# Reordered first loads, two gate buffers, and a last norm whose factor is applied to tokens, in a one-core decoder step

## The edit

- Start: the first two `w_in` units are issued behind the 27 parameter rows, the constants in two parts; the parameters are turned ahead of the second half of the prompt; the squares are split between ACT and DVE over four buffers and no longer stand behind the first weight splits; the split of the second unit stands behind the first norm; `outf`'s shift rows are computed once, after the norm.
- Behind the loop: the first six sigmoids of the second gate alternate between `ex` and `gat`.
- `wcol`: its first two tiles are issued with the embedding's other early loads, some units earlier.
- End: the state rows are turned after 8 of the last 16 units. ACT multiplies x by `norm_f` alone, and PE turns tiles 0 to 7 one per unit during units 8 to 15; the rest follow behind. The sum of squares goes to three columns (tokens on partitions), and DVE and ACT scale the token rows by the factor, half rows at a time; each half is stored by itself.

```diff
+SQ_ACT, SQ_DVE = (0, 1, 4, 6), (2, 3, 5, 7)
...
+            gb_buf = (ex[:, 0:NT], gat[:])
...
+        def squares(j):
+            return (nsq + nrm)[j % 4]
...
-            sp.dma_start(cst[:], a["const"]).then_inc(cst_in, 16)
+            sp.dma_start(cst[:, 0:C_AM], a["const"][:, 0:C_AM]).then_inc(cst_in, 16)
...
-            low_start = (OFF_LOW, OFF_LOW + RW, OFF_LOW + RW + RA, OFF_LOW + RW + RA + P)
-            for u in range(2):
-                load_unit(in_columns(low_start[u]), u)
...
-            sp.wait_ge(xt_dve, 6)
+            low_start = (OFF_LOW, OFF_LOW + RW, OFF_LOW + RW + RA, OFF_LOW + RW + RA + P)
+            for u in range(2):
+                load_unit(in_columns(low_start[u]), u)
+            sp.dma_start(cst[:, C_AM:], a["const"][:, C_AM:]).then_inc(cst2_in, 16)
...
-                    sp.dma_start(gb_dram[u - 1], gat[:]).then_inc(gb_saved[(u - 1) % 2], 16)
+                    sp.dma_start(gb_dram[u - 1], gb_buf[(u - 1) % 2]).then_inc(gb_saved[(u - 1) % 2], 16)
...
             def ple_loads():
                 sp.wait_ge(cst_in, 16)
                 sp.wait_ge(unit_done, U_FFN + 7 * KT)
+                for u in range(2):
+                    col_load(u, u, False)
                 for t in range(NS):
                     sp.dma_start(ptok[t * NB:t * NB + NB, 0, :], a["p_sample"][0, :, t, :]).then_inc(ple_in, 16)
                 sp.dma_start(ptok[:, 1:3, :], a["p_prompt"][0, 0].rearrange("(u p) c -> p u c", p=P)).then_inc(ple_in, 16)
...
-                if u == 0:
-                    col_load(0, 0, False)
-                    col_load(1, 1, False)
...
+            for k in range(2):
+                cols = slice(k * D // 2, (k + 1) * D // 2)
+                for u, done in ((0, y_dve), (1, y_act)):
+                    sp.wait_ge(done, k + 1)
+                    sp.dma_start(a["o_y_p"][0, u * P:(u + 1) * P, cols], ytok[:, 1 + u, cols]).then_inc(stored, 16)
+            sp.wait_ge(y_dve, 3)
+            sp.wait_ge(y_act, 3)
             for t in range(NS):
                 sp.dma_start(a["o_y_s"][:, t, :], ytok[t * NB:t * NB + NB, 0, :]).then_inc(stored, 16)
...
+            pe.wait_ge(rows_in, 16 * ROW_LOADS)
+            for b in range(2):
+                pe.wait_ge(xt_dve, b + 1)
+                for k in range(8):
+                    cols = slice((b * 8 + k) * P, (b * 8 + k + 1) * P)
+                    done = pe.transpose(bank[b][:, k * NPAR:(k + 1) * NPAR], rows[0:NPAR, cols], cst[0:NPAR, C_ID:C_ID + NPAR])
+                done.then_inc(par_mm, 1)
...
+            for b, to in enumerate((6, 7, 2, 3)):
+                if b >= 2:
+                    pe.wait_ge(xt_act, b - 1)
...
-                pe.wait_ge(sq_ready, j + 1)
+                pe.wait_ge(sq_ready if j in SQ_ACT else sq_done, (SQ_ACT if j in SQ_ACT else SQ_DVE).index(j) + 1)
                 for h in range(2):
-                    done = mm(bank[7][:, 0:NX], ones, nsq[j % 2][:, h, 0:NX], j == 0 and h == 0, j == 7 and h == 1)
+                    done = mm(bank[7][:, 0:NX], ones, squares(j)[:, h, 0:NX], j == 0 and h == 0, j == 7 and h == 1)
                 done.then_inc(sum_mm, 1)
...
+            def to_tokens(k):
+
+                j, kc = k // 2, slice((k % 2) * P, (k % 2 + 1) * P)
+                few, many = (bank[4], bank[5]) if j % 2 == 0 else (bank[7], bank[6])
+                pe.wait_ge(fin_gain, k + 1)
+                if k == 0:
+                    pe.wait_ge(small_read, 4)
+                if j >= 2 and k % 2 == 0:
+                    pe.wait_ge(y_read, 2 * (j - 1))
+                turn(few[0:SAMP, kc], nrm[j % 2][:, k % 2, NB:NB + SAMP])
+                for u in range(2):
+                    o = NB + SAMP + u * P
+                    done = turn(many[:, u * 256 + (k % 2) * P:u * 256 + (k % 2 + 1) * P], nrm[j % 2][:, k % 2, o:o + P])
+                if k % 2:
+                    done.then_inc(y_turn, 1)
+
+            for k in range(KT // 2, KT):
+                unit_ready(U_PLE + k, scaled, 4 * KT + k - 1)
+                unit_part(k % 2, xh, xl, NB, NX, 0, 1)
+                embed(k, k % 2)
+                to_tokens(k - KT // 2)
+            for k in range(KT // 2, KT - 2):
+                to_tokens(k)
+            pe.wait_ge(scaled, 5 * KT)
+            pe.wait_ge(acc_ready, 3 * KT)
+            for u in range(3):
+                o = 0 if u == 0 else SAMP + (u - 1) * P
+                done = mm(bank[0][:, u:u + 1], acc[:, o:o + P], ones[:, 0:1], True, True)
+            done.then_inc(sum_mm, 1)
+            for k in range(KT - 2, KT):
+                to_tokens(k)
...
-            hi(0, 0, 0)
-            hi(1, 1, 0)
-
             def norm(k, width):
                 if k == 0:
-                    for j in range(8):
-                        if j >= 2:
-                            act.wait_ge(sum_mm, j - 1)
-                        act.activation(nsq[j % 2][:, :, :], rga[:, 2 * j:2 * j + 2, :], ACT.Square).then_inc(sq_ready, 1)
+                    for j in SQ_ACT:
+                        act.wait_ge(xt_dve, 5 + j // 2)
+                        act.wait_ge(xt_act, 1 + j // 2)
+                        if j >= 4:
+                            act.wait_ge(sum_mm, j - 3)
+                        act.activation(squares(j)[:, :, :], rga[:, 2 * j:2 * j + 2, :], ACT.Square).then_inc(sq_ready, 1)
+                        if j == 4:
+                            hi(0, 0, 0)
...
             norm(0, NX)
+            hi(1, 1, 0)
             norm_split(0, NX, xh)
...
-                act.wait_ge(ga_saved, 16 * KT)
-                if u:
-                    act.wait_ge(gb_saved[(u - 1) % 2], 16 * ((u - 1) // 2 + 1))
-                act.activation(gat[:], bank[u % 2][:, 0:NT], ACT.Sigmoid).then_inc(gb_ready, 1)
+                if u == 0:
+                    act.wait_ge(mixed, 3 * KT)
+                elif u == 1:
+                    act.wait_ge(ga_saved, 16 * KT)
+                else:
+                    act.wait_ge(gb_saved[u % 2], 16 * (u // 2))
...
+            for k in range(2):
+                act.wait_ge(gb_saved[k], 16 * 3)
...
+            def final_gain(k):
+                j = k // 2
+                act.wait_ge(x_done, 5 * KT + k + 1)
+                if j >= 2:
+                    act.wait_ge(y_turn, j - 1)
+                act.activation(nrm[j % 2][:, k % 2, NB:], rga[:, k, NB:], ACT.Identity, scale=par[:, k, GFIN:GFIN + 1]).then_inc(fin_gain, 1)
+
+            def tokens(j):
                 act.wait_ge(y_turn, j + 1)
-                b3 = (2, 3, 4) if j % 2 == 0 else (5, 6, 1)
+                few, many = (bank[4], bank[5]) if j % 2 == 0 else (bank[7], bank[6])
                 cols = slice(j * 256, (j + 1) * 256)
-                act.activation(ytok[0:SAMP, 0, cols], bank[b3[0]][0:SAMP, 0:256], ACT.Copy).then_inc(y_read, 1)
-                for u in range(2):
-                    act.activation(ytok[:, 1 + u, cols], bank[b3[1 + u]][:, 0:256], ACT.Copy).then_inc(y_read, 1)
+                act.activation(ytok[0:SAMP, 0, cols], few[0:SAMP, 0:256], ACT.Copy).then_inc(y_read, 1)
+                act.activation(ytok[:, 1:3, cols], many[:].rearrange("p (u c) -> p u c", u=2), ACT.Copy).then_inc(y_read, 1)
+
+            for k in range(KT // 2, KT):
+                if k >= 10 and k % 2 == 0:
+                    tokens((k - 10) // 2)
+                final_gain(k - KT // 2)
+                ple_gate(k, k % 2, k // 2)
+                if k + 2 < KT:
+                    hi(U_PLE + k + 2, k % 2, (U_PLE + k) // 2 + 1)
+            tokens(3)
+            final_gain(8)
+            final_gain(9)
+            final_gain(10)
+            final_gain(11)
+            tokens(4)
+            final_gain(12)
+            final_gain(13)
+            tokens(5)
+            final_gain(14)
+            final_gain(15)
+            norm(3, 3)
+            tokens(6)
+            tokens(7)
+            act.wait_ge(rms_inv, 4 * 4)
+            act.wait_ge(y_read, 2 * 8)
+            for k in range(2):
+                cols = slice(k * D // 2, (k + 1) * D // 2)
+                act.activation(ytok[:, 2, cols], ytok[:, 2, cols], ACT.Identity, scale=sums[:, 2:3]).then_inc(y_act, 1)
+            act.activation(ytok[0:SAMP, 0, 0:D // 2], ytok[0:SAMP, 0, 0:D // 2], ACT.Identity, scale=sums[0:SAMP, 0:1]).then_inc(y_act, 1)
...
+                dve.wait_ge(par_mm, b + 1)
+                dve.tensor_copy(par[:, 8 * b:8 * b + 8, :], bank[b][:, 0:8 * NPAR].rearrange("p (k t) -> p k t", k=8)).then_inc(xt_dve, 1)
             for b in range(4):
                 dve.wait_ge(xt_mm, 7 + b)
-                dve.tensor_copy(rga[:, 4 * b:4 * b + 4, 40 + P:NX], bank[(6, 7, 0, 1)[b]][:].rearrange("p (k t) -> p k t", k=4)).then_inc(xt_dve, 1)
-            lo(0, 0)
-            lo(1, 1)
+                dve.tensor_copy(rga[:, 4 * b:4 * b + 4, 40 + P:NX], bank[(6, 7, 2, 3)[b]][:].rearrange("p (k t) -> p k t", k=4)).then_inc(xt_dve, 1)
+            for j in SQ_DVE:
+                dve.wait_ge(xt_dve, 5 + j // 2)
```

(162 more changed lines are left out.)

26 lines of the change are left out of this document (9 added, 17 removed).

## The program it belongs to

```python
xn = rmsnorm(x, norm_mix);  P = xn @ w_in          # both branches and the two merge gates
uc = causal_conv(u);  h = rg_lru(uc)               # branch A
o_b, S_last = rwkv7(z)                             # branch B, low-rank columns wd, ad, gd
g_a, g_b = sigmoid(P[gate columns])
x = x + (g_a * ((h * gelu(gate)) @ w_rg_o) + g_b * (o_b @ w_rw_o)) @ w_o
hf = relu(rmsnorm(x, norm_ffn) @ w_up);  x = x + (hf * hf) @ w_down
x = x + sigmoid(rmsnorm(x, norm_ple) @ w_ple_gate) * (p_i @ w_ple)
y = rmsnorm(x, norm_f)     # rmsnorm(x, g) = x * rsqrt(mean(x*x) + eps) * g
```

## Where the time went without the edit

| what | value |
|---|---|
| median of three runs | 2641.2 us (2640.57 to 2642.54) |
| profiled execution, its span | 2640.9 us, 2639.0 us |
| PE busy | 2560.3 us (97%) |
| DVE, ACT busy | 1588.5 us (60%), 1122.9 us (43%) |
| PE busy and granted clock, 40 to 50 us | 1.33 + 4.57 us, 0.50 |
| the same, 1224 to 1248 us | 16.09 us, 0.91 |
| the same, 1248 to 1260 us | 12.00 us, 0.76 |
| the same, 2495 to 2520 us | 23.21 us, 0.86 |
| the same, 2600 to 2610 us | 10.00 us, 1.00 |
| DMA rate, 2630 to 2639 us, other engines idle | 259 GB/s |

### One profiled run, no edit

One profiled execution on the slowest core, in us unless ns is written; L12 is line 12 of the kernel. 1 busy time (PEld: TensorE's weight loads), 2 busy tenths in 40 slices (PEclk: granted clock), 3 DMA queues, 4 the chain that ended last, 5 costly groups with the idle time before them and its releaser, 6 DMA issues.

```text
span 2639.0 us, 58393 instructions
## 1 busy us (share of the span) xinstructions
PE 2560.3 (97%) x23356; PEld 2402.8 (91%) x23356; DVE 1588.5 (60%) x2802; ACT 1122.9 (43%) x1514; POOL 62.8 (2%) x59
## 2 busy tenths in 40 slices
PE   5999999999999999998999999999999999999997
PEld 4988888888888888887899999999999999999996
DVE  5667777776776677775444556655444444445665
ACT  3544555555444445554333333444324324323333
POOL 0000000000000000000000000000000000000000
PEclk8999999999999999999999999999999999999999
DMA  5543334334343434343466765565655655655653
GB/s 158 154 113 93 105 94 108 98 96 109 96 112 96 112 91 108 91 110 82 135 184 185 219 189 159 161 169 163 173 161 159 174 160 160 174 159 161 168 145 97
DMA packets 699658, 361.60 MB, mean 137 GB/s; under 512 B 43905, under 2 KB 698531, under 8 KB 698659
## 3 DMA queue, kind: packets, MB, share of 16 engines
q1 hardware_dynamic: 699598, 360.76, 50.3%
HBM read 346.13 MB, written 14.59 MB: 137 GB/s over the span
## 4 chain that ended last, share of the span: by engine, by line
PE 90%; DVE 5%; DMA 2%; ACT 1%; issue 1%; SPq 0%; DVEq 0%; ACTq 0%
PE bank L615 89%; DVE sd L1678 1%; PE bank L644 1%; DVE yc L1352 1%; DMA raw<-w_in 1%; DVE wl L1690 1%; DVE nrm L1352 0%; DVE bv L1352 0%; DMA gb_scratch<-gat 0%; DVE wl L1346 0%; ACT ysq L1169 0%; DVE sd L1355 0%; DMA ga_scratch<-gat 0%; DMA nsq<-ga_scratch 0%; ACT sd L1172 0%
## 5 line engine op out<-in xcount | busy, mean ns | idle before, releaser
L615 PE MATMUL bank<-xh,wh 128*128 128x288 f32 (+1 forms) x3136 | 1001.5, 319 | 15.9 <-DVE xl L1349 8.8
L615 PE MATMUL bank<-xh,wl 128*128 128x288 f32 (+1 forms) x3136 | 931.0, 297 | 1.4 <-issue 1.4
L615 PE MATMUL bank<-xl,wh 128*128 128x288 f32 (+1 forms) x3136 | 931.4, 297 | 0.0
L615 PEld LDWEIGHTS bank<-xh,wh 128*128 128x128 f32 x3136 | 592.7, 189 | 55.2 <-issue 13.6
L1346 DVE TENSOR_TENSOR wl<-raw,wh 128x2048 fp32r<-128x2048 f32 x206 | 472.0, 2291 | 233.8 <-ACT wh L1040 233.8
L615 PEld LDWEIGHTS bank<-xl,wh 128*128 128x128 f32 x3136 | 594.2, 189 | 6.0
L615 PEld LDWEIGHTS bank<-xh,wl 128*128 128x128 f32 x3136 | 593.5, 189 | 1.6 <-issue 1.6
L615 PE MATMUL bank<-sbh,wl 128*128 128x288 f32 x1792 | 532.1, 297 | 0.0
L615 PE MATMUL bank<-sbh,wh 128*128 128x288 f32 x1792 | 529.4, 295 | 1.6 <-DVE wl L1346 1.6
L615 PE MATMUL bank<-sbl,wh 128*128 128x288 f32 x1792 | 529.9, 296 | 0.0
L1040 ACT ACTIVATE wh<-raw 128x2048 fp32r<-128x2048 f32 x206 | 392.7, 1906 | 285.4 <-PE bank L615 276.2
(11 more groups left out here) (276 smaller groups left out, 2457.6 us busy)
## 6 DMA issues: line engine op xcount, KB each, us to landing
raw<-w_in SPq DMA_DIRECT2D x116, 1024.0 KB, 5.6
raw<-w_up SPq DMA_DIRECT2D x64, 1024.0 KB, 6.3
raw<-w_down SPq DMA_DIRECT2D x64, 1024.0 KB, 5.9
raw<-w_rg_o SPq DMA_DIRECT2D x16, 1024.0 KB, 6.0
raw<-w_rw_o SPq DMA_DIRECT2D x16, 1024.0 KB, 6.0
raw<-w_o SPq DMA_DIRECT2D x16, 1024.0 KB, 5.9
raw<-w_ple_gate SPq DMA_DIRECT2D x16, 1024.0 KB, 6.0
s<-state_rwkv SPq DMA_DIRECT2D x32, 128.0 KB, 4.0
```

The lines of the kernel that those rows point to most:

```text
L615: return pe.matmul(out, lhsT, rhs, start=start, stop=stop, skip_group_check=True)
```

## Measured

Faster: a run takes 0.71% less time than it did.

| | before | after |
|---|---|---|
| median | 2640.89 us (2640.45 to 2642.54, 4 runs) | 2622.58 us (2620.84 to 2623.28, 4 runs) |
| ratio, 95% interval | | 0.9929 (0.9911 to 0.9946) |
| span of the profiled execution | 2639.0 us | 2619.1 us |

The kernel became 18.3 us faster by the medians and 19.9 us shorter by the spans; 2611 us had been forecast, in a range that ends at 2622 us. The view of single tiles gives first and last start of each kind of instruction, and so a ledger by stage. The kernel before: last gate of the loop, first and last matmul on `sbh` (the high part of the activations in the projections and the FFN), first and last on `wcol`.

A forecast was written before the change was run, and what follows sets the result against it. PE, busy 97% of the span, was taken to bound the kernel nearly everywhere; gains of 7 (start), 12 (gate units), 6 (embedding) and 4 us (end), summed as 29 to 31 us, gave 2611 us, range 2601 to 2622 us.

The forecast's parts named there:

- Start: Start of the kernel: loads behind the parameter rows and squares on two engines were to gain 7 us.
- The step that failed: Start: the sums of squares start near 18 us and take 8 us with two buffers more, 8 us gained.
- its unlikely case: Late parameter rows delay the start by 15 us and turns break PE's flow: 2648 us; slower had chance 0.02.
- DVE behind the norm: Start, up to DVE's split: shorter norm steps give back about the moved second split's 2.2 us; shift rows add.
- Gate units: Second gate behind the loop: two buffers give the store a unit's time more, 12 us gained.
- The clock: Gate units: the granted clock of 0.76 and 0.91 behind the waits is worth some 3 us.
- the three parts: Gate units: PE's stop of 7.9 us, the clock's some 3 us, a smaller wait's 2 us; taken as 12 us.
- Embedding and end: Embedding: earlier `wcol` loads gain 6 us; end: state rows and half the turns moved earlier gain 4 us.
- the forecast's 6 us: Embedding: earlier `wcol` loads remove PE's 3.87 us wait and the 0.86 clock over 25 us, 6 us gained.
- The forecast's parts of the end: End: former 29 us, about 20 us still taken, about 6 us PE cost between the last units; taken as 4 us.

## Afterwards

### Why the forecast was right on three stages and wrong on the start

The kernel became 18.3 us faster, and the main cause is the second buffer for the gates behind the loop: that stretch is 14.0 us shorter, and with the single buffer put back alone it is 14.9 us longer again, and the kernel took 2636.1 us (0.9975 of the kernel before, against 0.9929). The embedding and the end give another 9.8 us, and the start took 3.7 us back.

- **Start: forecast 7 us gained, measured 3.7 us lost.** The step that failed is the estimate that the sums of squares start near 18 us once they no longer stand behind the weight loads. They started at 29.2 us; that they then take about 8 us held (8.7 us). The change also put the turning of the parameters ahead of that of the prompt's second half, and PE takes its work in order: that half was turned at 26.3 us, and at 13.0 us with the parameter turns put back behind the sums. The 27 parameter rows landed only at 24.4 us, 12.1 us behind the issue of the last; PE stood 10.6 us for them. The forecast had named late rows, but only as its unlikely case. With the parameter turns back behind the sums, and the two first weight loads back ahead of the rows, the kernel took 2612.4 us (ratio 0.9879) and the third unit started at 59.97 us against 67.14 us before and 69.37 us in the changed kernel, with everything else of the new start kept. That this is about the 7 us that had been forecast is partly luck: the sums end 10.4 us earlier than before (24.2 against 34.6 us), PE then stands 6.1 us for the rows, and up to the last gate of the loop 5.6 us are left. With the turns alone put back the sums started at 15.4 us but stood 7.4 us for a square behind the first weight split, since those weights had been moved behind the rows and landed at 26.4 us; the third unit started 2.8 us earlier than in the changed kernel, and the time, 2621.1 us, is not clear of the changed kernel's. So both new orders cost: the turns that wait for the rows, and the weights that queue behind them.
- **Why the rows are late.** From 20 to 24 us the DMA engines move 30 GB/s at a share of 0.08 to 0.15. With half of each full row loaded, by as many loads, the rows landed 2.6 us earlier, so their bytes queue somewhere narrow. That is worth some 5 us for whole rows (an estimate, twice 2.6 us); the rest of the 12.1 us stays open. From 16 to 20 us the DMA engines were in use at a share of 0.89, with weight loads issued behind the rows. The Trainium skill's page "DMA: Bandwidth & Descriptors", section "Why a DMA increments its semaphore by 16 and not by 1", says that software can split a contiguous row, with an outer dimension that is a multiple of 16, so that it spreads over the DMA engines. The trace agrees that these rows were not spread so: each went as one packet (18 packets between 2 and 8 KB for 18 half rows), and the share is that of 1.3 to 2.4 of 16 engines. With the rows written as 16 pieces the packets of 8 KB and more stayed 77 (76 in the changed kernel), so a split was not reached, and that it is one engine was not shown.
- **DVE behind the norm.** It had been taken that DVE's work from the norm's factor to the split of the third unit stays about even. It took 26.9 us against 28.0 us before (42.45 to 69.37 us, 39.12 to 67.14 us), and 1.2 of the 28.0 us were parameter copies that now stand earlier. A part not forecast is the clock: PE had stood for 3.9 us until 69.4 us (3.0 us before the change), and the two units behind ran in 14.90 us instead of 13.39 us, with a clock of 0.90 from 70 to 85 us, where it had been 1.00.
- **Gate units: forecast 12 us, measured 14.0 us.** The mechanism held: ACT's queue stood for the store of the one buffer and held back evictions that PE needed. PE's waits of 7.9 us for ACT and 2.0 us for a weight split fell to 0.3 us together, as forecast, and the clock behind them rose from 0.91 and 0.76 to 1.00. Of the 14.0 us 9.6 us are these waits, and 4.4 us are PE's busy time for the same matmuls (135.8 us at a mean clock of 0.97 before, 131.4 us at 1.00 after). The clock had been put at some 3 us, and the three parts, 12.9 us, had been taken as 12 us.
- **Embedding and end: forecast 10 us, measured 9.8 us, in nearly the same parts.** Early `wcol` tiles give 5.8 us (put back late alone, the stretch from the last FFN matmul to the last `wcol` matmul took 130.4 us against 124.6 us), as the forecast's 6 us; the kernel's time in that run, 2629.7 us, is not clear of the changed kernel's. The turns and state rows between the last units cost the embedding 4.7 us (a stretch shorter by only 1.1 us in spite of the 5.8 us), where 6 us had been forecast; the end behind them is 8.7 us shorter, at 20.1 us, where about 20 us had been forecast. The forecast's parts of the end, 29 less 20 less 6 us, make 3 us, which had been taken as 4 us.

Gates, embedding and end add up to 23.8 us by the trace, against 22 us forecast. The start is 10.7 us off, and the forecast as a whole 11.6 us by the medians (2611 us against 2622.6 us).

### What to carry to other kernels

Before work is moved ahead in an in-order queue, read when the data of all that now stands in front of it lands, and not when its load is issued: here a small set of parameter rows held back the large input behind it. Many one-row loads can land late (here 12.1 us behind the last issue), so issue them early but place their consumers late. And where a narrow buffer makes one engine wait for a store, count what else stands in that engine's queue: the cost is the other engine's wait and what follows from it, here 14 us where the wait in sight was 7.9 us.

### What the runs showed of the hardware that was not expected

- 27 small loads of 64 KB at most, issued from 3.8 to 12.3 us, landed only at 24.4 us; issued behind the weight loads, the last at 23.03 us, they landed at 30.3 us, 7.3 us behind that issue.
- The price of standing is larger than the waits in sight: PE's waits of 8.4 us (for ACT) and 2.1 us (for DVE) in the run with one gate buffer came with a stretch 14.9 us longer, with a granted clock of 0.92 and 0.88 over the 36 us from 1229 us, where it is 1.00 in the kernel with two buffers.
